# Moving the K/V projections, the row gathers and the gated-weight loads of a state-space layer

**Profile.** How to read it: one execution, slowest core, us unless ns; L and a number is a source line. 1 busy time by engine, 2 the same in 40 slices (tenths; PEclk the granted TensorE clock), 3 DMA queues, 4 the chain that set the end, 5 groups by cost and what they waited for, 6 DMA issues and landing times.

```text
span 987.5 us, 15580 instructions; the slowest of 8 cores (973.5 to 987.5 us)
## 1 busy us (share of the span) xinstructions
PE 889.1 (90%) x6281; PEld 824.3 (83%) x6281; DVE 587.0 (59%) x1030; ACT 448.5 (45%) x745; POOL 102.4 (10%) x139
## 2 busy tenths in 40 slices
PE   4999887989878999999999998999997988679998
PEld 3888776889747999999999997989876768379998
DVE  7897895387743465555543446675342246558984
ACT  3544432355433433333332425433365447449863
POOL 2012222100403200000000000000011101530000
PEclk9989998989999999999999999899999999689999
DMA  8736336443202233333435435444562159449991
GB/s 266 204 120 147 95 90 151 160 182 128 86 1 94 106 128 128 128 131 141 145 113 207 145 133 205 161 147 161 214 236 88 47 191 340 156 165 309 343 326 68
DMA packets 24527, 157.65 MB, mean 160 GB/s; under 512 B 3584, under 2 KB 4080, under 8 KB 7972
## 3 DMA queue, kind: packets, MB, share of 16 engines
q1 hardware_dynamic: 21568, 142.36, 43.1%
q0 software_dynamic: 2576, 12.16, 3.5%
q10 hardware_dynamic: 312, 2.13, 0.6%
HBM read 150.94 MB, written 5.70 MB: 159 GB/s over the span
## 4 chain that ended last, share of the span: by engine, by line
PE 72%; DVE 10%; issue 6%; ACT 5%; DMA 5%; POOL 2%; SPq 0%; DVEq 0%; ACTq 0%; POOLq 0%
PE ps L553 16%; PE ps L555 16%; PE ps L554 16%; PE ps L638 10%; PE ps L2086 3%; DVE round L532 3%; ACT round L526 2%; DVE arena L833 2%; DMA arena<-y_rows,token_at 2%; PE ps L1715 2%; DMA arena<-tap_rows 1%; POOL mV L1238 1%; DMA y_rows<-arena 1%; DVE arena L855 1%; DMA arena<-in_memT 1%
## 5 line engine op out<-in xcount | busy, mean ns | idle before, releaser
L553 PE MATMUL ps<-round,round 128*128 128x356 f32 (+4 forms) x1240 | 392.0, 316 | 28.1 <-DVE round L532 11.4
L554 PE MATMUL ps<-round,round 128*128 128x356 f32 (+4 forms) x1240 | 387.5, 313 | 0.0
L555 PE MATMUL ps<-round,round 128*128 128x356 f32 (+5 forms) x1224 | 382.6, 313 | 0.0
L532 DVE TENSOR_TENSOR round<-arena,round 128x2048 fp32r<-128x2048 f32 (+1 forms) x99 | 222.8, 2251 | 113.4 <-ACT round L526 112.6
L526 ACT ACTIVATE round<-arena 128x2048 fp32r<-128x2048 f32 (+1 forms) x107 | 201.1, 1879 | 115.9 <-PE ps L555 98.4
L553 PEld LDWEIGHTS ps<-round,round 128*128 128x128 f32 (+3 forms) x1240 | 222.4, 179 | 34.9 <-issue 14.5
L554 PEld LDWEIGHTS ps<-round,round 128*128 128x128 f32 (+3 forms) x1240 | 222.2, 179 | 3.1
L555 PEld LDWEIGHTS ps<-round,round 128*128 128x128 f32 (+3 forms) x1224 | 219.5, 179 | 2.5
L638 PE MATMUL ps<-arena 128*128 128x256 f32 x512 | 122.0, 397 | 14.5 <-ACT arena L584 14.0
L638 PEld LDWEIGHTS ps<-arena 128*128 128x128 f32 x512 | 100.3, 199 | 30.9 <-issue 15.4
L833 DVE TENSOR_TENSOR arena<-arena 128x32 f32<-128x32 f32 (+9 forms) x192 | 100.9, 546 | 12.2 <-ACT arena L1762 1.7
(11 more groups left out here) (323 smaller groups left out, 881.1 us busy)
## 6 DMA issues: line engine op xcount, KB each, us to landing
arena<-in_wstream SPq DMA_DIRECT2D x115, 1024.0 KB, 5.5
arena<-in_wstream SPq DMA_DIRECT2D x8, 768.0 KB, 6.5
arena<-tap_rows SPq DMA_DIRECT2D x8, 512.0 KB
arena<-in_xu SPq DMA_DIRECT2D x1, 2112.0 KB, 19.2
y_rows<-arena ACTq DMA_DIRECT2D x4, 520.0 KB
arena<-in_memT SPq DMA_DIRECT2D x2, 1024.0 KB, 7.1
arena<-in_ckT POOLq DMA_DIRECT2D x2, 1024.0 KB, 10.7
arena<-in_cv POOLq DMA_DIRECT2D x2, 1024.0 KB, 14.7
```

Of the source, the lines that this page charges most:

```text
L532: nc.vector.tensor_tensor(w_lo(n)[:, 0:t], raw(n)[:, 0:t], w_hi(n)[:, 0:t].bitcast(F32), ALU.subtract) \
L553: t.matmul(out, hi1, hi2, start=start, stop=False)
L554: t.matmul(out, hi1, lo2, start=False, stop=False)
L555: return t.matmul(out, lo1, hi2, start=False, stop=stop)
```

**Timings so far.**

| what | value |
|---|---|
| measured time, median of 3 runs | 990.0 us (987.37 to 994.1) |
| the profiled execution's own time | 989.34 us |
| span of its slowest core (core 5) | 987.5 us |
| spans of the eight cores | 973.5 to 987.5 us |
| mean granted TensorE clock, by core | 0.957 to 0.963 of full speed |
| TensorE matmuls busy | 889.1 us (90%) |
| VectorE busy | 587.0 us (59%) |
| ScalarE busy | 448.5 us (45%) |
| GpSimd busy | 102.4 us (10%) |
| TensorE on the chain that ended last | 72% |

**Task.**

```python
def ssm_mixer(u, h0_re, h0_im, lam_re, lam_im, b_re, b_im, c_re, c_im, d_skip, log_step, w_glu, b_glu):
    ...
    bur = jnp.einsum('blgc,gpc->blgp', ug, bbr)
    bui = jnp.einsum('blgc,gpc->blgp', ug, bbi)
    ...
    pr, pi_, hr, hi = jax.vmap(scan_one, in_axes=(None, None, 0, 0))(a_r, a_i, bur, bui)
    ...
    yc = (jnp.einsum('blgp,gcp->blgc', hr, c_re.astype(f32))
          - jnp.einsum('blgp,gcp->blgc', hi, c_im.astype(f32)))
    y = yc.reshape(bt, L, D_MODEL) + d_skip.astype(f32) * uf
    g = jax.nn.gelu(y)
    out = g * jax.nn.sigmoid(g @ w_glu.astype(f32) + b_glu.astype(f32))
    return out.astype(u.dtype), hr[:, -1], hi[:, -1]

def mem_kv(mem, g_in, w_kv, k_g):
    kv = (rms_norm(mem, g_in) @ w_kv).reshape(bt, N_MEM, 2, MEM_HEADS, MEM_HEAD_DIM)
    return rms_norm(kv[:, :, 0], k_g), kv[:, :, 1]
```

**Patch.** GpSimd gathers block k - 1 behind the skip terms of block k + 1, where it gathered block k. The last two K/V units of layer 0 and unit 5 now lie in the blocks: one half between Q and W, one behind y, where one half of a block lay behind y and unit 5 and one half lay outside. Unit 4 comes behind K of block 0. Both parts of the taps product come behind W. The splits of the third and the fourth gated weight move ahead of the gates, that of the first query weight from step 6 (ScalarE) or 7 (VectorE) of the gates to 3 or 4, and the loads of the third and the fourth gated weight wait for the last taps product in place of the last of y, with the store of the final states behind them in the queue.

```diff
-                hi_no[n], hi_before[n] = (2, 3, 1, 0)[UNITS[n][1]], None
+                hi_no[n], hi_before[n] = (2, 3, 1, 4)[UNITS[n][1]], None
...
+            plan_four("Y", k)
             if k + 1 < NB:
-                plan_half(0, 6 + k // 2, k % 2)
+                plan_half(0, 5 + k, 1, bank=7)
         held.clear()
-        plan_half(0, 7, 1)
...
-            gates = [None] * 2 + [scan_done] * 2 + [samples_done] + [attention_done] * 4 + [None, selected]
+            gates = [None] * 2 + [taps_done] * 2 + [samples_done] + [attention_done] * 4 + [None, selected]
...
-            store_final(sp)
             load(10)
             load(11)
+            store_final(sp)
...
                 if k + 1 < NB:
                     pool_skip(L, k + 1)
-                pool_gather(L, k)
+                if k >= 1:
+                    pool_gather(L, k - 1)
+            pool_gather(L, NB - 1)
... ScalarE
+            a_taps(L, 0)
             kv(4)
-            a_taps(L, 0)
-            kv(5)
             for k in range(NB):
                 if k + 1 < NB:
                     a_ca(L, k + 1)
                     a_qb(L, k + 1)
                     a_taps(L, k + 1)
                     a_turned(L, k + 1)
+                    a_kv(L, 0, 5 + k, 0)
                     a_last(L, k + 1)
...
                     a_edges(L, k + 1)
-                    a_kv(L, 0, 6 + k // 2, k % 2)
-            a_kv(L, 0, 7, 1)
-            for m in range(KT):
+                    a_kv(L, 0, 5 + k, 1)
+            for m in range(KT - 2):
                 a_yT(L, m)
+            a_split(L, GLU0 + 2)
+            a_yT(L, KT - 2)
+            a_yT(L, KT - 1)
+            a_split(L, GLU0 + 3)
             for m in range(KT + 1):
-                if m in (2, 4):
-                    a_split(L, GLU0 + 1 + m // 2)
-                if m == 6:
+                if m == 3:
                     a_split(L, MQ[0])
... VectorE
             v_split(L, GLU0 + 1)
-            for m in range(KT):
+            for m in range(KT - 2):
                 v_yT(L, m)
+            v_split(L, GLU0 + 2)
+            v_yT(L, KT - 2)
+            v_yT(L, KT - 1)
+            v_split(L, GLU0 + 3)
             for m in range(KT + 1):
-                if m in (2, 4):
-                    v_split(L, GLU0 + 1 + m // 2)
-                if m == KT - 1:
+                if m == 4:
                     v_split(L, MQ[0])
... TensorE
             kv(3)
             pe_select(pe)
+            pe_k(pe, 0)
             kv(4)
-            pe_k(pe, 0)
-            kv(5)
             for k in range(NB):
                 if k + 1 < NB:
                     pe_k(pe, k + 1)
                     pe_q(pe, k + 1)
-                pe_y_taps(pe, k, 0)
-                if k + 1 < NB:
+                    pe_kv(pe, 0, 5 + k, 0)
                     pe_w(pe, k + 1)
-                pe_y_taps(pe, k, 1)
+                for i2 in range(2):
+                    pe_y_taps(pe, k, i2)
                 for i2 in range(2):
                     pe_y_states(pe, k, i2)
                 if k + 1 < NB:
-                    pe_kv(pe, 0, 6 + k // 2, k % 2)
-            pe_kv(pe, 0, 7, 1)
+                    pe_kv(pe, 0, 5 + k, 1)
             pe_yT(pe, range(KT - 2))
             pe_glu(pe)
```

More of the change, by code:

```diff
@@ L212, in hybrid_step @@
         QKV0, WO0, LAST_KV = UNO[("qkv", 0)], UNO[("wo", 0)], UNO[("kv", 1, 7)]
-        hi_no, hi_before, hi_last = {}, {}, {}
+        hi_no, hi_before, hi_last = {}, {}, {0: UNO[("glu", 0)]}
         for n in SPLIT_UNITS:
             if UNITS[n][0] == "glu":
-                hi_no[n], hi_before[n] = (2, 3, 1, 0)[UNITS[n][1]], None
-                hi_last[hi_no[n]] = n
+                hi_no[n], hi_before[n] = (2, 3, 1, 4)[UNITS[n][1]], None
+                if hi_no[n] == 1:
+                    hi_last[1] = n
                 continue
@@ L318, in landed, with plan_half @@
             e.wait_ge(S(f"bank_free{n % 8}"), n // 8 + 1)
-        def plan_half(l, j, c):
-            key = item("kv", l, j, c)
+        def plan_half(l, j, c, bank=None):
+            key = item("kv", l, j, c, bank=bank)
             if c:
@@ L350, in hybrid_step @@
         item("idx")
+        plan_four("K", 0)
         plan_kv(0, 4)
-        plan_four("K", 0)
-        plan_kv(0, 5)
         for k in range(NB):
@@ L357, in hybrid_step @@
                 plan_four("Q", k + 1)
-            plan_four("Y", k, (0, 1))
+                plan_half(0, 5 + k, 0)
+                plan_four("W", k + 1)
+            plan_four("Y", k)
             if k + 1 < NB:
-                plan_four("W", k + 1)
-            plan_four("Y", k, (2, 3))
-            if k + 1 < NB:
-                plan_half(0, 6 + k // 2, k % 2)
+                plan_half(0, 5 + k, 1, bank=7)
         held.clear()
-        plan_half(0, 7, 1)
         for m in range(KT - 2):
@@ L507, in a_split @@
             landed_unit(L.e, n)
-            if hi_before[n] is not None:
+            if UNITS[n] in (("glu", 0), ("glu", 1)):
+                L.e.wait_ge(S("taps_used"), 2 * NB)
+            elif UNITS[n] == ("glu", 2):
+                L.e.wait_ge(S("y_out"), 16 * NB)
+            elif UNITS[n] == ("glu", 3):
+                await_full(L.e, ("Y", NB - 1, 3))
+            elif hi_before[n] is not None:
                 unit_used(L.e, hi_before[n])
[L510 to L513, removed]
             elif hi_no[n] == 4:
                 unit_used(L.e, QKV0 - 1)
-            elif n < QKV0:
-                L.e.wait_ge(S("taps_used"), 2 * NB)
             elif hi_no[n] == 2:
@@ L2623, in _, with taps_done @@
         def _(sp):
-            def scan_done(e):
-                await_full(e, ("Y", NB - 1, 3))
+            def taps_done(e):
+                e.wait_ge(S("taps_used"), 2 * NB)
             def attention_done(e):
@@ L2660, in _ @@
             load(9)
+            toeplitz(sp, 0)
             load(7)
-            toeplitz(sp, 0)
+            toeplitz(sp, 1)
             load(8)
-            toeplitz(sp, 1)
             toeplitz(sp, 2)
```

**Predicted.** VectorE was taken to set the pace in the blocks and be the chain in the gates, the TensorE-bound rest passing the gain on. Taps 1 plus gates 4 gave 5 us of 990: 985 us, range 978 to 991.

**Effect.** Slower: a run takes 1.1% more time than it did.

| | before | after |
|---|---|---|
| median time | 989.4 us | 1001.1 us |
| lowest to highest, 4 runs each | 987.4 to 994.1 us | 1000.8 to 1002.5 us |
| ratio to before, 95% interval | | 1.0114 (1.0077 to 1.0151) |
| span of the slowest core, profiled | 987.5 us (core 5) | 999.2 us (core 7) |
| mean granted clock, by core | 0.957 to 0.963 | 0.930 to 0.939 |

The change made the kernel 1.1% slower. The table's last row is the one to follow: in the profiled executions no core after has the clock that every core had before. Core times are taken only from the executions that the comparisons count; a median behind "Measured" is over all of a run's executions.

A forecast was written before the change was run, and what follows sets the result against it.

The forecast's parts named there:

- a gain of 1 us at the taps: End of the blocks: y's 4.63 us wait for the taps of block 3 shrinks by about 1 us.
- 4 us in the gates: Gates, where VectorE is the chain: splits of 2.29 and 2.21 us move into waits, about 4 us gained.
- removing the K/V half behind the last y: Behind the last y: removing this 3.72 us half brings nothing itself, as the rest waits for the last gather, over at 193.8.
- 27 us a block: Blocks: a half between Q and W delays W, y and v_ca by 3.7 us; 27 us in place of 24.5.
- the head start: Before the blocks: without unit 5, W of block 1 comes about 6 us earlier, down to nothing at W of block 3.
- The way named for the other side: Blocks stretched by the full 3.7 us and query weight not landed: 11 + 2 against 6 + 4, 993 us; slower by over 1% 0.04.

The follow-up runs named there:

- the first comparison: The changed kernel as described against the kernel before, four executions each: median 1001.1 us against 989.4 us, ratio 1.0114.
- the later run: The changed kernel run once more with nothing edited, against the kernel before: 1000.67 us, ratio 1.0061 (1.0003 to 1.0119).

**Why the prediction was wrong.**

Forecast were 985 us and a range of 978 to 991; measured were 1001.1 us. The sum had a gain of 1 us at the taps and 4 us in the gates, with nothing lost between.

**The main cause of the 1001.1 us is the held clock, which no step of the prediction had.** In the profiled execution of the changed kernel all eight cores show a granted clock of 0.81 of full speed, from about 90 to 240 us on most of them: between TensorE's two levels of 1.2 and 2.4 GHz. A K/V half (half a unit of the K/V projection) takes 4.49 us in place of 3.72. In all four executions of the first comparison the slowest core had a mean clock of 0.927 to 0.932, and 26 of the 32 cores were below 0.945, which is called held here (free is 0.945 or more). The same kernel ended at 999.2 us on its slowest core there, and at 990.3 us in two later executions in which no core was held; before, without held cores, it is 987.3 us. So of the 11.7 us about 9 are the clock and about 3 the order, by the slowest core. Inside the executions of a later run held and free cores of the changed kernel differ as much: 996.6 and 986.2 us, medians.

That the change itself makes the clock fall more often rests on counts, and is not shown beyond them. With the kernel before 38 of 304 cores were held, with the changed kernel 14 of 56 in the later run and 26 of 32 in the first, with the old order of the K/V halves and the rest of the change 2 of 56. Every execution counted, it is 98 of 456 before, 36 of 88 with the changed kernel run again and 10 of 80 with the old order of the halves. With the same instructions and the K/V halves multiplying zeros it was 6 of 72 (10 of 80), so what TensorE multiplies seems to matter and not only when. The cores of an execution are not independent draws, and chips may differ, so the counts show a direction and no rate. Nor does each held core count for the changed stretch: of the four in the profiled execution of the later run, two were held from about 150 to 320 us and two from about 805 to 955 us, where the change moves nothing. The Trainium skill, "TensorE: Matmul & The Clock Gate", section "Seeing it yourself", tells of a peak-current limiter that sets the clock of a whole die to 13/16 (81.2%) while its cores run dense matmuls, and that all-zero operands don't trip it. By that rule the level of 0.81 and, in direction, the run on zeros agree with these traces; that it takes a whole die does not, as two cores of a die were held beside two free ones.

**That removing the K/V half behind the last y brings and costs nothing was the wrong step of the order.** The prediction held that the rest waits for the last gather, over at 193.8 us before. In the changed kernel the gather of the block before it became the wait: with no half left behind the last y, and the store and gather of block 2 among the taps, xT and the gated weights, TensorE stood 6.58 us for it (7.28 us on a free core; 1.28 us on a core with the old order of the halves). No run put this one half back alone. Some 12 us of product come behind that gather (180.5 to 192.1 us in the kernel before), so the last gather no longer matters. After the wait TensorE ran at the level of 1.2 GHz, with a granted clock of 0.50 for 3.5 to 5 us on free cores: from the gather to the last turned tile they took 15.0 us, against 12.9 us with the old order of the halves.

**The block was sized right, the head start was not.** 27 us a block were forecast, 26.8 measured on a free core and 29.6 on a held one. But the chunk inputs of block 1 were to come about 6 us earlier, a head start that the longer blocks use up by block 3. On free cores they reached VectorE only 2.2 us earlier than before (98.1 against 100.3 us, means of 4 and 8 cores), and two blocks, each 2.1 us longer than the 24.7 us of before, use up more than that: the store of y of block 2 came at 160.4 us in place of 155.0 us in the kernel before and 157.5 us with the old order of the halves. The 2.9 us between the last two, 4.9 us more from that store to the end of its gather (21.3 against 16.4) and the 2.1 us of slow clock are the 9.9 us between the changed kernel and the one with the old order at the last turned tile; at the end a free core shows 8.4 us.

**The gains were about right in sum.** The wait for the taps was 0.37 us on the profiled core in place of 4.63, though two of the four free cores of the later run still waited 3.6 and 4.1 us, so that 1 us is not shown by itself. With only the later gathers and the earlier loads and splits of the weights changed, no core waited for the last taps, and a free core took 977.8 us against 982.2: a gain of 4.4 us where 5 were forecast for the taps and the gates.

The way named for the other side, 993 us by stretched blocks and a late query weight, was not what happened: the weight was there, and the first split between the gates ran without a wait for it.

**What to carry to other kernels.**

Look at the granted clock of every core, and at where in the span it fell, before a difference of one per cent is explained, and compare free cores with free cores: here one execution had cores of one program 10 us apart. Filler work behind the last step is not idle load; before it is moved forward, ask which transfer it covers, and check the transfer before the one that now ends last. A transfer that is put behind another in a full stretch can hand its delay on (here from a store of 5.5 us to a gather of 13.4 us), so judge such a move by the wait at its consumer and not by the transfer itself.

**What the runs showed of the hardware.**

TensorE's granted clock has a third value here beside 1.00 and 0.50: 0.81, held for some 150 us at a time, also over waits of 1.3 to 1.8 us; behind a wait of 6.58 us it was 0.50 for about 5 us and then 0.81 again. In the run with both halves behind y, cores 4 and 5 had it from about 90 to 240 us and their neighbours on the die did not. It could begin at other points as well: in the profiled execution of the changed kernel run again, at about 150 us on cores 4 and 5, until about 320, and at about 805 us on cores 6 and 7, until about 955.

It came by pairs of cores: in all 126 executions whose cores are on record, of all the kernels here, cores 0 and 1, 2 and 3, 4 and 5, 6 and 7 had a mean clock below 0.945 both or neither (140 pairs of 504 both, none one alone).

A store of 520 KB of y took 4.9 to 5.4 us until its gather began with the old order of the halves and the rest of the change, 5.5 to 7.9 us when xT was held behind it, and 9.5 to 12.6 us in the changed kernel, with xT's load issued 1.6 to 3.0 us ahead. The order of the two does not set it alone: in the kernel before, with the load 0.8 to 1.4 us behind the store, it took 5.2 to 10.1 us.
